# Where side work is called: modulation steps, a table step and the high halves moved in a two-block kernel

### What does this kernel compute?

```python
def first_block(...):
    for i in range(DEPTH):
        mod = jax.nn.silu(c) @ ada_w[i] + ada_b[i]
        shift, scale, gate = jnp.split(mod[:, None, :], 3, axis=-1)
        h = x * (1.0 + scale) + shift
        ...                                # attention_mixer, then s5_mixer
        x = layer_norm(alpha * x + gate * ((y * jax.nn.silu(z)) @ w_out[i]), ln_g[i], ln_b[i])

def s5_mixer(...):
    for rev in (0, 1):
        yc_dir, h_ctx = s5_scan(flip_seq(uc, rev), abar, bbar, cmat, h0)
        y_dir, _ = s5_scan(flip_seq(u, rev), abar, bbar, cmat, h_ctx)
        ...
    g = jax.nn.gelu(t)
    return g * jax.nn.sigmoid(g @ w + bias)

def hybrid_layer(...):
    mod_l = (jax.nn.silu(c) @ w_ada + b_ada)[:, None, :]
    mod_c = jax.nn.silu(c_ctx) @ w_ada + b_ada
    hl = rms_norm(xl, norm_mix) * (1.0 + sc1_l) + sh1_l
    hc = rms_norm(xc, norm_mix) * (1.0 + sc1_c) + sh1_c
    # hl @ w_in, hc @ w_in; attention, mLSTM and pooling; w_out; SwiGLU
```

### What does the change do?

Four places of `flow` are edited. After the S5 layer's norm (`LN2`) 7 steps of the backlog are called instead of 4, and the 3 steps inside the S5 stage, between the second and third `leave`, are gone; so the same steps are done, three of them later. At the first pair of `enter` (`u == 0`) the two stacks are called ahead of `enter` instead of behind it. In both layers of the second block `HalvesHB` is called ahead of the backlog steps (3 in the first layer, 2 in the second) instead of behind them.

```diff
@@ flow of the whole kernel, after LN2
             step(ln)
             step(backlog, 2)
             step(ln)
-            step(backlog, 4)
+            step(backlog, 7)
             on(Ctx2())
@@ S5.flow, halves(u, between)
             part("turn", u)
             part("turn", u + 1)
             between()
-            if 0 < u < 16:
+            if u < 16:
                 some(1 + (u // 2 + 1) % 2)
             for i in (u, u + 1):
                 if i + 4 < 16 or 20 <= i + 4 < 32:
                     part("back", i + 4)
                 part("enter", i)
-            if u == 0:
-                some(2)
@@ S5.flow, end
         for q in range(2):
             part("panels", q)
             part("leave", q)
-        step(backlog, 3)
         part("panels", 2)
         part("panels", 3)
@@ Layer, flow
             on(rm1)
             step(backlog, l)
             on(second_half(rm1))
+            on(HalvesHB())
             step(backlog, 3 - l)
-            on(HalvesHB())
             gates = on(Gates())
```

### What does the profiler show before the change?

One profiled execution on the slowest core, in us unless ns is written; L12 is line 12 of the kernel. 1 busy time (PEld: TensorE's weight loads), 2 busy tenths in 40 slices (PEclk: granted clock), 3 DMA queues, 4 the chain that ended last, 5 costly groups with the idle time before them and its releaser, 6 DMA issues.

```text
span 2404.5 us, 34352 instructions
## 1 busy us (share of the span) xinstructions
PE 2139.7 (89%) x13733; PEld 1664.6 (69%) x13733; DVE 1386.5 (58%) x2689; ACT 935.7 (39%) x1837; POOL 449.6 (19%) x425
## 2 busy tenths in 40 slices
PE   6969788879979998599999977999999998878998
PEld 4847666757736598499667534778888867547998
DVE  5639586856678976465465556443333345555555
ACT  3324545544122164354334444232222225544443
POOL 0028878705941100000000010000000010000000
PEclk8989999989989999699999987899999999889999
DMA  8163545487488675966732211432323343216553
GB/s 286 44 216 106 151 129 165 118 274 216 157 264 276 181 260 209 343 185 171 223 98 88 88 36 53 160 97 94 105 71 91 110 126 111 71 53 202 184 167 114
DMA packets 434294, 366.44 MB, mean 152 GB/s; under 512 B 66462, under 2 KB 412846, under 8 KB 431958
## 3 DMA queue, kind: packets, MB, share of 16 engines
q1 hardware_dynamic: 392212, 320.87, 43.2%
q0 software_dynamic: 7680, 26.44, 3.1%
q10 hardware_dynamic: 34242, 16.92, 2.5%
HBM read 317.58 MB, written 54.92 MB: 155 GB/s over the span
## 4 chain that ended last, share of the span: by engine, by line
PE 70%; DVE 14%; ACT 5%; DMA 5%; POOL 2%; issue 2%; SPq 1%; ACTq 1%; DVEq 0%; POOLq 0%
PE ps L119 67%; PE ps L122 3%; DVE A L88 3%; DVE A L102 2%; POOL A L88 2%; DVE R L88 2%; ACT A L115 2%; DVE A L93 1%; DMA wbuf<-ctab 1%; DVE A L92 1%; DVE A L105 1%; SPq L125 1%; DMA wbuf<-in_ada_w 1%; DVE A L96 1%; ACT A L116 1%
## 5 line engine op out<-in xcount | busy, mean ns | idle before, releaser
L119 PE MATMUL ps<-R,R 128*128 128x256 f32 (+1 forms) x4128 | 898.5, 335 | 14.5 <-DVE R L88 7.6
L119 PEld LDWEIGHTS ps<-R,R 128*128 128x128 f32 x4128 | 661.4, 193 | 92.3 <-ACT R L115 9.1
L119 PE MATMUL ps<-HR,R 128*128 128x512 f32 (+1 forms) x2304 | 644.1, 364 | 43.1 <-DVE R L88 31.6
L88 DVE TENSOR_TENSOR R<-wbuf,R 128x1024 fp32r<-128x1024 f32 (+1 forms) x344 | 375.3, 1104 | 375.0 <-ACT R L115 374.8
L119 PEld LDWEIGHTS ps<-HR,R 128*128 128x128 f32 x2304 | 412.5, 193 | 113.6 <-issue 25.3
L115 ACT ACTIVATE R<-wbuf 128x1024 fp32r<-128x1024 f32 (+1 forms) x344 | 293.1, 862 | 282.9 <-PE ps L119 239.0
L115 ACT ACTIVATE A<-ps 128x512 f32<-128x512 f32 (+4 forms) x400 | 209.3, 556 | 455.8 <-PE ps L119 322.5
L88 DVE TENSOR_TENSOR A<-A 128x128 f32<-128x128 f32 (+4 forms) x868 | 322.4, 402 | 83.7 <-ACT A L115 58.7
L119 PE MATMUL ps<-A 128*128 128x64 f32 (+12 forms) x1864 | 293.2, 361 | 23.7 <-DVE A L88 7.2
L88 POOL TENSOR_TENSOR A<-A 128x512 f32<-128x512 f32 (+3 forms) x186 | 218.3, 1185 | 390.9 <-ACT A L115 201.5
L119 PEld LDWEIGHTS ps<-A 128*128 128x128 f32 (+5 forms) x1864 | 188.2, 185 | 78.4 <-issue 42.9
(11 more groups left out here) (113 smaller groups left out, 1650.7 us busy)
## 6 DMA issues: line engine op xcount, KB each, us to landing
wbuf<-in_w_ada SPq DMA_DIRECT2D x48, 1024.0 KB, 5.2
wbuf<-in_ada_w SPq DMA_DIRECT2D x24, 1024.0 KB, 8.8
wbuf<-in_w_out SPq DMA_DIRECT2D x24, 1024.0 KB, 5.9
wbuf<-in_w_ffn_gate SPq DMA_DIRECT2D x22, 1024.0 KB, 5.3
wbuf<-in_w_ffn_up SPq DMA_DIRECT2D x22, 1024.0 KB, 5.8
wbuf<-in_w_ffn_down SPq DMA_DIRECT2D x32, 704.0 KB, 4.5
wbuf<-in_attn_w_in SPq DMA_DIRECT2D x20, 1024.0 KB, 6.9
ctab<-A ACTq DMA_DIRECT2D x64, 256.0 KB, 2.8
```

Source lines behind the costliest of these rows:

```text
L88: return self.op(lambda e: e.tensor_tensor(out, a, b, op))
L119: return self.op(lambda e: e.matmul(out, lhsT, rhs, start=start, stop=stop, skip_group_check=True))
```

### How long did it take before?

| quantity | value |
|---|---|
| time, median of 3 (lowest to highest) | 2407.87 us (2406.28 to 2410.14) |
| profiled execution: its time, its span | 2406.28 us, 2404.5 us |
| TensorE matmul busy (PE) | 2139.7 us, 89% |
| VectorE (DVE), ScalarE (ACT), GpSimd (POOL) busy | 58%, 39%, 19% |
| mean granted TensorE clock | 0.934 of full speed |
| chain that ended last | PE 70%, DVE 14%, ACT 5%, DMA 5% |
| median time to landing of a 1,024 KB panel of `in_w_ada` | 5.2 us |
| bytes moved in the slice from 962 to 1022 us | 343 GB/s |

### Faster or slower?

The edit cost 1.3% of the run time.

| quantity | before | after |
|---|---|---|
| time, median (lowest to highest) | 2409.01 us (2406.28 to 2412.90) | 2439.28 us (2435.67 to 2445.94) |
| ratio, 95% interval | 1 | 1.0128 (1.0099 to 1.0156) |
| profiled execution: its time, its span | 2406.28, 2404.5 us | 2442.23, 2440.4 us |
| PE, DVE, ACT, POOL busy | 89, 58, 39, 19% | 88, 57, 38, 18% |
| mean granted TensorE clock | 0.934 | 0.925 |

The ratio is 30.8 us of 2409 (23.8 to 37.6). The shares of the engines hardly move; the loss is seen only where a stage is followed from one event to the next.

What follows compares the result with a forecast made beforehand. The prediction took TensorE to bound the S5 entry, transfers its end, and VectorE's norm the start of each later layer. Its terms, 5.5 - 7 + 4 + 10 + 8 = 20.5 us, gave 2428 us, range 2413 to 2438.

Steps and rivals of the forecast that it cites:

- The layers: Second block, both layers: modulation row copied only after the high halves, key projection starts late; +10 us first, +8 us second.
- all 32, about 14 us: Key projection in the second block's layers: all 32 instructions, about 14 us, remain once it starts, formerly only part.
- The S5 entry: First enters: stacks first delay the copies freeing two banks; TensorE, the chain there, waits at the second; about +5.5 us.
- The S5 end: Transfers around the ctab wait: three panels less are 3.15 MB, 9 us at 343 GB/s; 7 us counted back.
- Behind the S5 layer's norm: At LN2, the context's transposes stand behind three more steps whose panels load late; 4 us more.
- 5.2 us to landing: Panel loads of the three added steps behind LN2: landing time taken as 5.2 us in the 4 us term.
- the same five terms: S5 entry +5.5, S5 end -7, LN2 +4, second block's first layer +10 and second layer +8; sum 20.5 us.

### Why the prediction had the mechanisms and missed the size

The forecast was 2428 us, 2413 to 2438; the time was 2439.28, above the range. The direction held. The main cause of the measured outcome is the new order of high halves and modulation steps in the two layers of the second block: that edit alone made the kernel 0.82% slower (19.8 us, 14.0 to 25.3), and the changed kernel with this one edit undone was as fast as the kernel before (ratio 1.0004, 0.9991 to 1.0017).

- **The layers, forecast +10 and +8 us.** The step was: ScalarE copies the modulation row out of PSUM only after the last high half, its part in splitting the norm's result; TensorE's second step behind the halves needs that row and waits in front of the key projection, which then runs undivided after the norm. That holds. TensorE waited 14.61 us and 9.69 us there, and the stages grew by 12.3 and 10.4 us. With only one step behind the halves, so that no matmul in front of the projection reads a row copied behind them, the time was that of the kernel before (ratio 0.9993, 0.9978 to 1.0008). So a late copy by itself cost nothing; the matmul that reads the late row did. Under-sized was what runs after the wait, "all 32, about 14 us": it was priced by rows at the full clock. The forecast's words leave half of the 32 instructions, some 7 us, at the time when the projection would now start, and that would give +7. Its +10 fits the end times instead: in the kernel before the projection ended near 1223.9 (18 of the 34 instructions that took 14.96 us from 1215.95 on), and 1219.5 + 14 is 9.6 us later. Behind the first layer's wait the granted clock was 0.50 from 1225.70 to 1232.50, which is 1.2 of 2.4 GHz, and one step's eight products took 1.94 us where 1.07 had been usual. Behind the second layer's wait it was 0.50 from 1980.90 to 1987.00, and the 32 instructions took 16.62 us. Projection and gates together, 48 instructions, took 22.61 and 23.59 us, where 48 would take 21.1 us at the rate of those 34. With this edit alone the clock stayed at 0.50 for 8.2 us behind the first wait, and they took 23.38 us.
- **The S5 entry, forecast +5.5 us, measured +8.8.** The step was: with the stacks (table steps on VectorE) ahead, the copies that free two PSUM banks come later, and TensorE, in the chain there, comes back to these banks and waits. That holds: it idled 5.47 us for VectorE's copies, at the first of the two banks and not at the second, by which the forecast went. That 5.47 lies so near 5.5 is in part luck: the other three traces with this order have waits of 5.14, 5.77 and 3.55 us. Of the missing 3.3 us 2.7 are again the clock: the 16 matmuls behind the wait took 3.68 us and the next turns 2.85 us, where 1.89 and about 1.9 us were usual. Another 0.5 us stands in the first projections (30.68 us, before 30.18), which took 30.65 us without this edit too, when the high halves alone were moved. Alone, the order of the stacks cost 4.8 us in time (1.2 to 8.7); 1.7 of the 8.8 us came back at the end of the S5 stage, and where the rest went is not shown.
- **The S5 end, forecast -7 us, measured -8.9.** Three panels less in a stretch full of transfers let the gated unit's weight be loaded earlier. That holds; with the moved steps alone the stage was 7.4 us shorter, and with the stacks first alone 1.7 us.
- **Behind the S5 layer's norm, forecast +4 us, measured +6.5.** The step was: the added steps' panels load late and hold up the context's transposes. That holds, but the 4 us were put down without a sum, with 5.2 us to landing, the median over the kernel. From 1176 to 1200 us the loads into the ring took 8.2 us by the median (5.1 to 13.1), and the DMA share was 1.08 from 1188 to 1197; in the kernel before the loads of this stretch took 7.9 us already. Counted from the reciprocal of the S5 layer's norm, the transposes started 10.1 us later: 4.6 us are the three steps' work at the pace of the kernel before (1.54 us each), 2.7 us waits for panels, and 2.7 us the slower clock of the last two steps (0.52 from 1188 to 1197). The transposes' copies came 8.2 us later; 1.7 us came back because the norm's sums behind them ran at a higher clock (7.70 us for 16 matmuls, before 9.87, behind a wait of 4.44 us). The moved steps as a whole, at the S5 end and here, made the kernel faster: alone -6.0 us (-9.4 to -2.7).

So the step that failed is the size: above all the pricing of the work behind a wait, taken at the full clock where 0.50 was granted, and in one term the landing of the panels, taken as 5.2 us where 8.2 were measured. The sum was 20.5 us, and the same five terms measured 29.1. All five terms were too small, measured at 1.2 to 1.6 times the forecast, and four of them are losses. With 29.1 us the forecast's sum would have been 2437 us; what is left to 2439.28 lies outside these five stages, and no trace assigns it to an edit.

On the clock, the Trainium skill ("TensorE: Matmul & The Clock Gate", Part 1) has two rates, 1.2 and 2.4 GHz, set by how busy the engine has recently been. The traces agree: 0.50 behind waits of 14.6 and 9.7 us, 1.00 for the same work in the kernel before, where the matmuls kept pace with the norm.

### What carries over to other kernels?

When a side job is interleaved with the main work, look in it for an instruction that needs an answer from another engine, and ask where that answer stands in the other engine's program: here one step behind the halves was free, and three in one layer and two in the other cost about 20 us together. Price a new TensorE wait at its length plus what the lower of the clock's two rates costs the work right behind it, as the rows of other waits in the same kernel show it. A change of several edits can hold a gain under a loss (the moved steps alone were 0.25% faster), so time each alone.

### What did the runs show of the hardware that was not expected?

Behind a TensorE wait of only 5.47 us the matmuls took twice their time (1.89 us ahead of it, 3.68 us behind), with a granted clock of 0.56 from 752.97 to 759.12, where the same stretch of the kernel before had 1.00 without a wait. Behind the waits of 14.6 us the clock was 0.50 for 6.8 us in the whole change and for 8.2 us with the high halves moved alone. And a 1 MB panel, which lands in 5.2 us by the median of the kernel, took 8.2 us by the median of a stretch with a DMA share of 1.08, up to 13.1 us; in the kernel before it was 7.9 us in the same stretch.
